# First expert chunks and w_mod's row blocks reordered in SyncE's one list of transfers, with the gate2 sums moved among w_out's products

## The edit

In SyncE's list, the blocks of w_mod are spread anew: one fewer behind the second half of group 8 and one fewer behind ("wo", 1, 1), one fewer behind ("wo", 0, 0), and three behind the two halves of group 10, which had none. VectorE's order follows: the squares of norm 2 (`NS`, 2) come after one block, where they came after three, and there are four blocks between the two rounds of attention B. The blocks have completion semaphores of their own. The first eight expert chunks are issued among the last w_out chunks (`CHUNKS_BEHIND`) and not behind them, and the accumulators' space takes chunks 2 and 5, where it took 6 and 7. The gate2 sums move from after the router into two steps ("G", 0 and 1) beside w_out's products, with one PSUM bank and a copy by ScalarE each. The filler `keep_busy` behind the router goes from 2 to 8 products.

```diff
@@ -58,23 +58,26 @@
     ("g", 7, 1), ("C2", 0), ("C1", 1), ("g", 8, 0), ("C2", 1), ("g", 8, 1), ("N", 2),
     ("g", 9, 0), ("B1", 0), ("g", 9, 1), ("B2", 0), ("g", 10, 0), ("B3", 0), ("B1", 1), ("g", 10, 1), ("B2", 1),
     ("wo", 0, 0), ("B3", 1), ("N", 0), ("wo", 1, 0), ("N", 1), ("M", 0), ("wo", 0, 1), ("M", 1),
-    ("wo", 1, 1), ("MT", 1), ("wo", 2, 0), ("M", 2), ("R", 0), ("MT", 2), ("wo", 2, 1), ("R", 1), ("wo", 3, 0), ("R", 2),
-    ("wo", 3, 1), ("R", 3), ("M", 3),
+    ("wo", 1, 1), ("MT", 1), ("wo", 2, 0), ("M", 2), ("G", 0), ("R", 0), ("MT", 2), ("wo", 2, 1), ("G", 1), ("R", 1),
+    ("wo", 3, 0), ("R", 2), ("wo", 3, 1), ("R", 3),
 ]
 
 
 DVE_STEPS = [
     ("mods", 5), ("D1", 0), ("mods", 1), ("D2", 0), ("DT", 0), ("CV", 0), ("mods", 2), ("D1", 1), ("mods", 1),
     ("D2", 1), ("CV", 1), ("NS", 3), ("mods", 2), ("C0", 0), ("N", 3), ("mods", 2), ("C1", 0), ("mods", 2),
-    ("C2", 0), ("C1", 1), ("mods", 1), ("C2", 1), ("mods", 3), ("N", 2), ("mods", 2), ("B1", 0), ("mods", 2),
-    ("B1", 1), ("A", 0), ("mods", 2), ("N", 0), ("NS", 1), ("mods", 1), ("N", 1), ("mods", 2), ("X", 0),
-    ("mods", 3), ("X", 1), ("M", 1), ("mods", 1), ("M", 2), ("X", 2), ("X", 3),
+    ("C2", 0), ("C1", 1), ("mods", 1), ("C2", 1), ("mods", 1), ("NS", 2), ("mods", 1), ("N", 2), ("mods", 2),
+    ("B1", 0), ("mods", 4), ("B1", 1), ("A", 0), ("mods", 2), ("N", 0), ("NS", 1), ("mods", 1), ("N", 1),
+    ("mods", 2), ("X", 0), ("mods", 2), ("X", 1), ("M", 1), ("mods", 1), ("M", 2), ("X", 2), ("X", 3),
 ]
 
 
 MODS_BEHIND = {("g", 3, 0): 2, ("g", 3, 1): 3, ("g", 4, 0): 1, ("g", 4, 1): 2, ("g", 5, 0): 1, ("g", 5, 1): 2,
-               ("g", 7, 0): 2, ("g", 7, 1): 2, ("g", 8, 0): 1, ("g", 8, 1): 3, ("g", 9, 0): 2, ("g", 9, 1): 2,
-               ("wo", 0, 0): 2, ("wo", 1, 0): 2, ("wo", 0, 1): 2, ("wo", 1, 1): 3}
+               ("g", 7, 0): 2, ("g", 7, 1): 2, ("g", 8, 0): 1, ("g", 8, 1): 2, ("g", 9, 0): 2, ("g", 9, 1): 2,
+               ("g", 10, 0): 2, ("g", 10, 1): 1, ("wo", 0, 0): 1, ("wo", 1, 0): 2, ("wo", 0, 1): 2, ("wo", 1, 1): 2}
+
+CHUNKS_BEHIND = {("wo", 1, 1): (0,), ("wo", 2, 0): (1,), ("wo", 2, 1): (2,), ("wo", 3, 0): (3, 4),
+                 ("wo", 3, 1): (5, 6, 7)}
 
 
 NORM_NO = {s[1]: i + 1 for i, s in enumerate(s for s in STEPS if s[0] == "N")}
@@ -208,15 +211,14 @@
         HID = XG + 2 * KT * CAP
         hid, hid_x = at(HID, 512), at(HID + 512, 512)
         hidT = at(HID + 1024, 8, CAP)
-        pgT = [at(HID + 1792 + 512 * u, 4, P) for u in range(2)]
+        pgT = [at(H1 + 3072 + 512 * u, 4, P) for u in range(2)]
         assert HID + 2816 <= XG + 5888
         junk, junk_1 = at(XG + 1024, 512), at(XG + 1792, 512)
         rw_sh = at(XG + 1536, KT, NE)
         junk_f = hid
-        gate1_b = at(ACC_B, D)
-        gate2_h = at(H1 + 3072, 1024)
-        EORDER = (4, 5, 2, 3, 0, 1)
-        eslot = [i * SLOT for i in EORDER] + [ACC_B, ACC_A]
+        gate1_b = at(XG + 2816, D)
+        gate2_h = at(HID + 1792, 1024)
+        eslot = [4 * SLOT, 5 * SLOT, ACC_B, 2 * SLOT, 3 * SLOT, ACC_A, 0, SLOT]
         fin_b, z = at(eslot[0], D), at(eslot[1], NT, D)
 
         m_rows = at(XG + 2304, 512)
@@ -267,7 +269,9 @@
         where = {it: n for n, it in enumerate(ITEMS)}
         NITEMS = len(ITEMS)
         slot_full = [ev(f"slot_full{s}") for s in range(NSLOT)]
-        eslot_full = [slot_full[i] for i in EORDER] + [ev("eslot_full"), ev("eslot_full_a")]
+        eslot_full = [slot_full[4], slot_full[5], ev("acc_b_full"), slot_full[2], slot_full[3], ev("acc_a_full"),
+                      slot_full[0], slot_full[1]]
+        mod_full = [ev("mod_full0"), ev("mod_full1")]
         mod_used, proj_used = ev("mod_used"), ev("proj_used")
         mods = [it for it in ITEMS if it[0] == "mod"]
         pes = [it for it in ITEMS if it[0] not in ("mod", "cols")]
...
@@ -372,6 +379,33 @@
             sp.dma_start(mem[0:KT // ADJ, XG + 2 * P:XG + (2 + ADJ) * P], norm2_g.rearrange("b (i c) -> (b i) c", c=ADJ * P))\
               .then_inc(ev("params_in"), 16)
             sp.dma_start(mem[0:32, XG + P:XG + 2 * P], b_mod[:, 0:4096].rearrange("b (k p) -> (b k) p", p=P)).then_inc(ev("params_in"), 16)
+            def expert_chunk(m, start):
+
+                j, s = m % 12, m % ESLOT
+                if j < 8:
+
+                    w, first, width, adj = (moe_w_gate, moe_w_up)[j % 2], (j // 2) * 512 * FF, FF, ADJ
+                else:
+
+                    w, first, width, adj = moe_w_down, (j - 8) * 2 * P * D, D, 1
+                run = adj * width
+                src = bass.AP(w.tensor, start + first, [[run, P], [P * run, SLOT // run], [1, run]])
+                dst = at(eslot[s], SLOT).rearrange("p (k n) -> p k n", n=run)
+                sp.dma_start(dst, src).then_inc(eslot_full[s], 16)
+
+            def first_chunk(m):
+
+                if m < 2:
+                    sp.wait_ge(ev("N_scaled"), 4)
+                elif m == 2:
+                    sp.wait_ge(ev("M_summed1"), 1)
+                elif m == 5:
+                    sp.wait_ge(ev("M_summed3"), 2)
+                else:
+                    slot = {3: 2, 4: 3, 6: 0, 7: 1}[m]
+                    sp.wait_ge(*used(ITEMS[last_in(slot, NITEMS)]))
+                expert_chunk(m, expert_at(0) * EXPERT)
+
             for n, it in enumerate(ITEMS):
                 slot = slot_of[n]
                 if last_in(slot, n) is not None:
...
@@ -409,33 +445,12 @@
                     dst = dst.rearrange("p (k n) -> p k n", n=512)
                     src = w_out[0, r0:r0 + 1024, n4 * 512:(n4 + 1) * 512].rearrange("(k p) n -> p k n", p=P)
                 sp.dma_start(dst, src).then_inc(slot_full[slot], 16)
-
-            def expert_chunk(m, start):
...
-            for m in range(12 * NE):
-                if m == 0:
-                    sp.wait_ge(ev("N_scaled"), 4)
-                elif 2 <= m < 6:
-                    sp.wait_ge(*used(ITEMS[last_in(EORDER[m], NITEMS)]))
-                elif m == 6:
-                    sp.wait_ge(ev("x1_ready"), 4)
-                elif m == 7:
-                    sp.wait_ge(ev("M_summed3"), 1)
-                elif m >= ESLOT:
-                    sp.wait_ge(main["slot_used"], m - ESLOT + 1)
+                for m in CHUNKS_BEHIND.get(it, ()):
+                    first_chunk(m)
+
+
+            for m in range(ESLOT, 12 * NE):
+                sp.wait_ge(main["slot_used"], m - ESLOT + 1)
                 expert_chunk(m, expert_at(m // 12) * EXPERT)
 
             sp.wait_ge(ev("main_done"), 1)
@@ -640,6 +655,10 @@
 
                     act.wait_ge(ev("M_summed0"), 1)
                     nc.scalar.activation(gate1_b, bank(4, 4), ACT.Copy).then_inc(ev("M_out0"), 1)
+                elif k == "G":
+
+                    act.wait_ge(ev("M_summed3"), n + 1)
+                    nc.scalar.activation(gate2_h[:, 512 * n:512 * n + 512], bank(6), ACT.Copy).then_inc(ev("M_out3"), 1)
                 elif k == "M" and n in (1, 2):
 
                     act.wait_ge(ev(f"M_summed{n}"), 1)
...
@@ -966,18 +980,24 @@
                 elif k == "B3":
                     pe.wait_ge(ev("B_probsT_out"), n + 1)
                     values(t_a, t_b, vB, lambda j, a: n, "B_mixed")
-                elif k == "M" and n in (0, 3):
-
-                    a = acc[2][:, D:] if n else acc[1][:, 0:D]
-                    pe.wait_ge(mod_used, 32 if n else 16)
-                    if n == 0:
-                        pe.wait_ge(ev("N_root"), NORM_NO[1])
-                        pe.wait_ge(ev("B_out"), 2)
-                    else:
-                        pe.wait_ge(ev("logits_read"), 1)
+                elif s == ("M", 0):
+
+                    pe.wait_ge(mod_used, 16)
+                    pe.wait_ge(ev("N_root"), NORM_NO[1])
+                    pe.wait_ge(ev("B_out"), 2)
                     for q in range(4):
-                        ins = mm(bank(4 + q), ones, a[:, q * 512:(q + 1) * 512], start=True, stop=True)
-                    ins.then_inc(ev(f"M_summed{n}"), 1)
+                        ins = mm(bank(4 + q), ones, acc[1][:, q * 512:(q + 1) * 512], start=True, stop=True)
+                    ins.then_inc(ev("M_summed0"), 1)
+                elif k == "G":
+
+                    pe.wait_ge(mod_used, 32)
+                    pe.wait_ge(ev("M_out0"), 1)
+                    if n == 1:
+                        pe.wait_ge(ev("M_out3"), 1)
+                    for h in range(2):
+                        ins = mm(bank(6)[XH * h:XH * h + XH, :], ones[:, 0:XH],
+                                 acc[2][:, D + 1024 * h + 512 * n:D + 1024 * h + 512 * n + 512], start=True, stop=True)
+                    ins.then_inc(ev("M_summed3"), 1)
                 elif k == "M":
 
                     a = acc[1][:, D:] if n == 1 else acc[2][:, 0:D]
@@ -1017,6 +1037,7 @@
                         pe.wait_ge(ev("rw_scaled"), 1)
                         mm(bank(7)[:, 64:320], ones, rw_sh, start=True, stop=True)
                     if n in (1, 2):
```

(65 more changed lines are left out.)

## What the kernel has to compute

```python
mod = (silu(c) @ w_mod[l] + b_mod[l]).reshape(b, 6, 1, 2048)          # 6 modulation rows of 2048
h = rmsnorm(x, norm1_g) * (1 + mod[:, 1]) + mod[:, 0]
proj = h @ w_in                        # columns of four head groups A, B, C, D
ya, yb, yc, yd = gated_conv(pa), window_attention(pb), mamba2_ssd(pc), stick_breaking_attention(pd)
mix = concat([rms(ya), rms(yb), rms(yc), rms(yd)]) @ w_out
x = x + mod[:, 2] * mix                # mod[:, 2] is gate1
h = rmsnorm(x, norm2_g) * (1 + mod[:, 4]) + mod[:, 3]
probs = softmax(h @ router_w)          # choose 1 of 4 expert groups, top 2 of its 4 experts
moe = sum over chosen e of gate_e * ((silu(h @ w_gate[e]) * (h @ w_up[e])) @ w_down[e])
out = rmsnorm(x + mod[:, 5] * moe, final_g)      # mod[:, 5] is gate2
```

## Where the time went without the edit

| | us |
|---|---|
| time, median of 3 runs (1539.91 to 1540.75) | 1539.92 |
| the profiled execution's own time | 1539.68 |
| its span in the profile | 1537.7 |
| TensorE (PE) busy | 1441.9 (94%) |
| VectorE (DVE) busy | 564.9 (37%) |
| ScalarE (ACT) busy | 175.3 (11%) |
| moved by DMA | 573.71 MB, mean 373 GB/s |

### Its profile

One profiled execution on the slowest core, in us unless ns is written; L12 is line 12 of the kernel. 1 busy time (PEld: TensorE's weight loads), 2 busy tenths in 40 slices (PEclk: granted clock), 3 DMA queues, 4 the chain that ended last, 5 costly groups with the idle time before them and its releaser, 6 DMA issues.

```text
span 1537.7 us, 16215 instructions
## 1 busy us (share of the span) xinstructions
PE 1441.9 (94%) x7112; PEld 755.1 (49%) x7112; DVE 564.9 (37%) x754; ACT 175.3 (11%) x317; POOL 14.2 (1%) x22
## 2 busy tenths in 40 slices
PE   4989999989997999999999999899999999999994
PEld 3767878878643555344434334244343443442431
DVE  4776678775863133222221211221212122211113
ACT  3000342111100112001001001011010110100102
POOL 2000000000000000000000000000000000000000
PEclk9999999999998999999999999999999999999998
DMA  9999979886796779999999999999999999999992
GB/s 341 369 364 351 386 293 382 317 348 233 307 362 219 300 291 398 421 420 420 420 421 420 420 421 420 421 419 420 420 411 409 404 421 420 420 421 384 404 416 91
DMA packets 120742, 573.71 MB, mean 373 GB/s; under 512 B 6686, under 2 KB 43690, under 8 KB 66730
## 3 DMA queue, kind: packets, MB, share of 16 engines
q1 hardware_dynamic: 118168, 566.39, 92.0%
q10 hardware_dynamic: 2452, 5.43, 1.0%
HBM read 569.71 MB, written 2.10 MB: 372 GB/s over the span
## 4 chain that ended last, share of the span: by engine, by line
PE 75%; DMA 16%; DVE 5%; SPq 2%; issue 1%; ACT 0%; ACTq 0%; DVEq 0%
PE ps L1119 21%; PE ps L1150 15%; PE ps L823 11%; DMA mem<-in_moe_w_up 11%; PE ps L1066 8%; PE ps L1042 6%; DMA mem<-in_w_mod 4%; PE ps L1087 3%; DVE mem L1310 2%; PE ps L1128 2%; PE ps L787 1%; SPq L389 1%; DVE mem L1276 1%; PE ps L1154 1%; DVE mem L1258 1%
## 5 line engine op out<-in xcount | busy, mean ns | idle before, releaser
L1119 PE MATMUL ps<-mem 128*64 128x512 f32 x2048 | 456.9, 596 | 21.3 <-DMA mem<-in_moe_w_up 18.0
L1119 PEld LDWEIGHTS ps<-mem 128*64 128x64 f32 x2048 | 141.0, 137 | 318.5 <-issue 318.3
L1258 DVE TENSOR_TENSOR mem<-mem,ps 128x1024 f32<-128x1024 f32 (+1 forms) x100 | 100.9, 1038 | 355.3 <-PE ps L1087 186.7
L1150 PE MATMUL ps<-mem 128*64 128x512 f32 x1024 | 226.4, 595 | 0.8 <-ACT mem L711 0.8
L823 PE MATMUL ps<-mem 128*128 128x256 f32 x864 | 189.9, 381 | 1.1 <-ACT mem L549 1.1
L1258 DVE TENSOR_TENSOR mem<-ps,mem 128x512 f32<-128x512 f32 (+4 forms) x88 | 57.1, 681 | 360.1 <-PE ps L1150 208.6
L823 PEld LDWEIGHTS ps<-mem 128*128 128x128 f32 x864 | 163.8, 191 | 24.9 <-ACT mem L549 1.5
L1276 DVE SCALAR_TENSOR_TENSOR mem<-mem 128x4096 f32<-128x4096 f32 x32 | 143.4, 4482 | 31.4 <-DMA mem<-in_w_mod 30.4
L1150 PEld LDWEIGHTS ps<-mem 128*64 128x64 f32 x1024 | 70.9, 137 | 143.2 <-issue 141.8
L1066 PEld LDWEIGHTS ps<-mem 128*128 128x128 f32 x1024 | 123.1, 196 | 15.8 <-issue 13.8
L1066 PE MATMUL ps<-mem 128*128 128x96 f32 x1024 | 128.6, 284 | 0.1
(11 more groups left out here) (256 smaller groups left out, 645.7 us busy)
## 6 DMA issues: line engine op xcount, KB each, us to landing
mem<-in_moe_w_gate SPq DMA_DIRECT2D x64, 2048.0 KB, 23.6
mem<-in_moe_w_up SPq DMA_DIRECT2D x64, 2048.0 KB, 25.8
mem<-in_moe_w_down SPq DMA_DIRECT2D x64, 2048.0 KB, 26.3
mem<-in_w_mod SPq DMA_DIRECT2D x32, 2048.0 KB, 9.4
mem<-in_w_mod SPq DMA_DIRECT2D x32, 1024.0 KB, 12.8
mem<-in_w_in SPq DMA_DIRECT2D x12, 2048.0 KB, 13.4
mem<-in_w_out SPq DMA_DIRECT2D x8, 2048.0 KB, 11.0
mem<-in_w_in SPq DMA_DIRECT2D x8, 1544.0 KB, 10.2
```

The lines of the kernel that those rows point to most:

```text
L1119: ins = mm(bank(own(e) + m)[XH * hf:XH * hf + XH, :], xg[e % 2][:, kt, 0:XH], ws[m][:, kk, hf * 512:(hf + 1) * 512], start=(kt == 0), stop ...
L1150: ins = mm(bank(own(e) + 1 + q)[XH * h:XH * h + XH, :], hidT[:, f, 0:XH], w[:, f % 2, c0:c0 + 512], start=(f == 0), stop=(f == 7))
L1258: return V.tensor_tensor(o, a, b, op)
```

## On the chip

Run time stayed within half a per cent, down by 0.32%.

| | before | after |
|---|---|---|
| median (20 runs each) | 1540.61 us | 1536.14 us |
| range | 1536.98 to 1543.56 | 1533.12 to 1538.92 |
| profiled execution's own time | 1539.68 | 1537.05 |
| span in the profile | 1537.7 | 1535.0 |

The ratio is 0.9968 (95%: 0.9960 to 0.9976), which is 4.9 us of 1540.61 (the two medians differ by 4.5). 10 us were forecast, and 1536.14 lies just above the range of 1526 to 1536. The two profiled executions differ by only 2.6 us, so the trace has to be read in stretches.

The account below looks back on a forecast made before the run. Between 305 and 558 us TensorE was taken as busy nearly all the time, except for waits before the group norm and w_out's fifth chunk. Sum: 1539.9 - 12 (earlier chunk) + 2 (gate2 sums) = 1530 us, range 1526 to 1536.

Parts of the forecast that it names:

- the sum: Whole kernel: 1539.9 - 12 + 2 = 1530 us, with the expert stage only shifted.
- The early squares should give 7 to 8 us: Before norm 2, where TensorE waits 7.01 us: squares formed after one block instead of three give 7 to 8 us.
- This should carry as far as w_out's first half: From norm 2 to w_out's first half: the 7 to 8 us from the early squares are kept that far.
- One block fewer saves one pass of 4.5 us before w_out's fifth chunk may be issued: Behind the last norm: one block fewer is left, saving a 4.5 us VectorE pass before that chunk's issue.
- the two terms: Early squares, 7 to 8 us, and one pass saved, 4.5 us: together w_out's fifth chunk some 12 us earlier.
- Expert chunk 0 only takes the block's place ahead of that chunk on the queues, so the DMA work ahead is the same and the chunk arrives some 12 us earlier: Queues ahead of w_out's fifth chunk: still 2 MB, 5 us at 420 GB/s, so it arrives some 12 us earlier.
- The gate2 sums among w_out's products cost 2 us, and taking them out of the routing brings hardly anything: w_out and routing: sums add about 2 us, estimated from 5.37 us for the old eight; the longer filler has similar length.
- Fetching expert chunks sooner brings nothing by itself, and the expert stage is only shifted: Experts: all eight slots are already full when the first is given back near 566 us, so no gain by itself.
- The strongest way to no gain: Chunk ahead of w_out and blocks in the last projection group starve TensorE 10 us more: 1541 us; no separate chance given.
- the likeliest case: Whole kernel: 1530 us; chances 0.88 faster, 0.07 within 0.2%, 0.05 slower.

## Looking back

### Why the direction was right and the size wrong

The kernel is faster, by 4.9 us (ratio 0.9968), mainly because TensorE no longer stands 7.01 us before the squares of norm 2; the 8 products behind it take 1.89 us and not 3.78. With only the squares put early in the old kernel, some 3.4 us came. The forecast was 10 us. It failed by two late landings that the new list itself brings and that the sum put at nothing: the second half of w_in's group 10 behind two blocks of w_mod, and w_out's fifth chunk behind expert chunk 0. With both taken away the kernel took 1527.13 us against 1541.17, ratio 0.9913, so together they cost 8.5 us, as the difference of the two ratios. Point by point, with times from one profiled execution each, counted from when TensorE was ready for that norm:

- **The early squares should give 7 to 8 us.** They gave 8.9 at the norm. That held.
- **This should carry as far as w_out's first half.** This step failed: w_out's first chunk started only 4.8 us sooner. The new list puts two blocks of w_mod behind the first half of group 10 and so ahead of its second half, and that half landed 2.72 us late; its products then took 15.61 us and not 14.08. Moving one block behind the second half took this wait away and no time (0.9977), because VectorE, whose order is fixed, then waited 5.81 us for that block ahead of a softmax that TensorE needed. Only when VectorE's pass over the block was moved as well was w_out's first chunk 4.3 us sooner, and the ratio 0.9949, with an interval that still overlaps that of 0.9968.
- **One block fewer saves one pass of 4.5 us before w_out's fifth chunk may be issued.** The issue came 12.8 us sooner, near the 12 that the two terms gave, but by luck: 4.8 came from above and 8.0 from the block. The block's removal also took away 3.48 us in which VectorE waited for it to land, a term that was left out, and this made up for what was lost in group 10.
- **Expert chunk 0 only takes the block's place ahead of that chunk on the queues, so the DMA work ahead is the same and the chunk arrives some 12 us earlier.** This step failed, and is the larger miss. The arrival moved by 7.2 us only: of the 12.8 us, 5.5 went into a longer landing (18.08 us and not 12.56). The count of transfers was the same, but not their timing. The block had to wait until VectorE gave its slot back, 8 us after the block ahead of it, and the queues had gaps in this part (a share of 0.77 and 0.86 in two stretches of 15 us). Chunk 0 had a free slot and went out ahead of both blocks, onto queues that were then nearly full (0.97 and 1.01). With chunk 0 issued right behind w_out's fifth chunk instead (and chunk 1 one place later), the wait of 4.82 us and the slow products behind it were gone and the kernel took 1529.92 us against 1541.79. The cost of its place is shown by three pairs of kernels that differ only in the places of the expert chunks, this one among them: the ratio fell from 0.9968 to 0.9919, from 0.9977 to 0.9941 and from 0.9949 to 0.9913, which is a gain of 7.5, 5.5 and 5.5 us, and the part of the trace from norm 2 to the experts was shorter by some 6, 6 and 7 us. In the third pair the chunk was issued at the same point and landed after 17.39 us with chunk 0 ahead and after 12.60 without. The Trainium skill (DMA: Bandwidth & Descriptors, section Queues, rings and completion order) says that each DMA engine consumes the descriptors of a ring in ring order; the trace agrees, as the transfer that stood behind chunk 0 landed 4.79 us later.
- **The gate2 sums among w_out's products cost 2 us, and taking them out of the routing brings hardly anything.** From w_out's fifth chunk to the experts it took 83.14 us before and 83.72 after, so 0.6 more: 2.2 for the sums (two times 1.08 us in the rows), less 1.2 for a fifth chunk whose products were slowed a little less (15.56 us for 16.77), less 0.4 from w_out's last chunk to the experts. That held.
- **Fetching expert chunks sooner brings nothing by itself, and the expert stage is only shifted.** It held until the last expert: from the first gather product to ScalarE's first step behind the last expert's gate and up products it took 940.89 us before and 940.90 after. Behind it, the last 64 down products took 16.88 us and not 13.96, at a lower granted clock. In all six profiles with the new list they took 15.54 to 16.91, in both with the old one 13.95 or 13.96, so part of the gain seems to be given back there; what brings it about was not tried.

In the profiled pair this adds up: 7.2 less 0.6 less 2.9, less 0.9 by which the start of the kernel was slower, is 2.8 us, and the spans differ by 2.7. Over 20 runs each the difference is 4.9 us; that pair is 2 us on the poor side.

The strongest way to no gain had named the right two places, the chunk ahead of w_out and the blocks in the last projection group, with 10 us more in waits. They cost 8.5 us, and had been left out of the likeliest case. That the kernel is still faster is due to the rest of the change, which without these two landings brings 13.4 us and not 10.

### What to carry to other kernels

Here all transfers go out by one list, and a prefetch of 2 MB ahead of a transfer that TensorE was about to need cost 5.5 to 7.5 us, though the queues had had gaps there before the change. So look at the queues' share as it will be after the change, and put a prefetch behind the next transfer that an engine will wait for. When an entry is taken out of the list, count the wait for its landing as well as the pass over it. When a block is moved in such a list, move the pass that uses it in its consumer's order as well, or the wait moves to the consumer and back to the engine that it was taken from.

### What the runs showed of the hardware

A short wait can cost more than its own length, or no more than that. In the changed kernel, waits of 2.16 and 4.82 us before 32 products of w_out raised their time from 13.97 to 15.67 and 15.56 us; the granted clock's mean is 0.91 from 440 to 460 us, where it was 1.00 before. Before w_out's fourth chunk a wait of 2.20 us (chunk 0 issued later) and one of 2.29 us (the old kernel with the squares early) came with 15.67 and 15.61 us as well. But at the same place waits of 2.24 us (the old kernel), 2.28 us (one block moved in group 10) and 2.35 us (that and chunk 0 moved) left the products at 13.97 us. The length of the wait alone doesn't tell which it will be.

In the Trainium skill (TensorE: Matmul & The Clock Gate, section What's actually happening) an idle array is at 1.2 GHz, half of the full clock. The trace agrees in that means as low as 0.50 appear behind the 8.88 us of idling before w_out's fifth chunk in the old kernel:

```profile
475.00:480.00 5.00, 4.78 (x6) 2.19 (x7) 0.00 (x0) 0.00 (x0) 0.00 (x0) 0.50 0.96 351
```
